# Compression from strided reads of the turned flow, queries prepared in two tiles

**Profiler page.** How to read it: one execution, slowest core, us unless ns; L and a number is a source line. 1 busy time by engine, 2 the same in 40 slices (tenths; PEclk the granted TensorE clock), 3 DMA queues, 4 the chain that set the end, 5 groups by cost and what they waited for, 6 DMA issues and landing times.

```text
span 1437.6 us, 18188 instructions
## 1 busy us (share of the span) xinstructions
PE 1301.8 (91%) x5836; PEld 891.2 (62%) x5836; DVE 968.2 (67%) x2322; ACT 547.2 (38%) x1129; POOL 363.0 (25%) x378
## 2 busy tenths in 40 slices
PE   8999999999999999999899989768887989788877
PEld 6997888877988888877685734323343535343333
DVE  4687665565677556585864787777767677777755
ACT  4553544444664444454762222222222221222221
POOL 0104000000000000012503555444444444444540
PEclk9999999999999999999999999999999999999999
DMA  9714755645415555554423999999999999999997
GB/s 361 270 59 104 227 183 184 195 175 205 147 32 184 195 184 195 170 209 154 176 112 131 421 420 421 421 421 421 421 421 421 421 421 421 422 422 421 421 421 308
DMA packets 97538, 406.90 MB, mean 283 GB/s; under 512 B 6955, under 2 KB 44524, under 8 KB 60748
## 3 DMA queue, kind: packets, MB, share of 16 engines
q0 software_dynamic: 39552, 276.60, 46.9%
q1 hardware_dynamic: 57932, 129.60, 26.4%
HBM read 404.84 MB, written 1.07 MB: 282 GB/s over the span
## 4 chain that ended last, share of the span: by engine, by line
PE 56%; DMA 22%; DVE 9%; issue 8%; ACT 2%; POOL 2%; DVEq 0%; SPq 0%; POOLq 0%; ACTq 0%
DMA uv_proj<-in_peer_uv,prob 17%; PE ps_up L825 8%; PE ps L756 7%; PE ps L757 6%; PE ps L758 6%; PE ps L937 6%; PE ps_up L827 4%; DMA arena_u<-in_peer_uv,prob 3%; PE ps_up L756 3%; PE ps_up L758 3%; PE ps_up L757 3%; PE ps L1007 2%; DMA uv_mk<-in_peer_uv,prob 2%; PE ps_up L907 1%; POOL small L1851 1%
## 5 line engine op out<-in xcount | busy, mean ns | idle before, releaser
L2085 DVE TENSOR_TENSOR w_low<-ring,w_high 128x1024 fp32r<-128x1024 f32 x140 | 165.1, 1221 | 47.0 <-ACT w_high L1334 39.9
L825 PE MATMUL ps_up<-hT_both,w_high 128*128 128x512 f32 x512 | 182.0, 398 | 0.9 <-DVE hT_both L2078 0.9
L1334 ACT ACTIVATE w_high<-ring 128x1024 fp32r<-128x1024 f32 x140 | 140.4, 1052 | 69.8 <-PE ps L758 69.8
L937 PE MATMUL ps<-arena_u,sco 128*128 128x512 f32 x256 | 124.7, 632 | 33.5 <-ACT sco L1632 33.5
L937 PE MATMUL ps<-arena_v,sco 128*128 128x512 f32 x192 | 105.3, 678 | 50.3 <-ACT sco L1632 50.3
L827 PE MATMUL ps_up<-hT_both,w_low 128*128 128x256 f32 x512 | 143.7, 281 | 0.0
L1632 ACT ACTIVATE sco<-const,prob 128x128 f32<-128x128 f32 x256 | 84.7, 391 | 150.3 <-DVE prob L2785 128.9
L1644 ACT ACTIVATE prob<-prob 128x4 f32<-128x4 f32 (+2 forms) x67 | 13.8, 206 | 322.6 <-DVE prob L2775 322.6
L937 PE MATMUL ps<-ring,sco 128*128 128x512 f32 x256 | 116.5, 604 | 17.5 <-ACT sco L1632 17.5
L1857 POOL TENSOR_SCALAR small<-small 128x1 f32<-128x1 f32 x8 | 4.3, 534 | 491.8 <-ACT arena_v L1366 491.8
L2775 DVE CUSTOM_DVE_ANT_0 arena_u<-arena_u,nat 128x1024 f32<-128x1024 f32 x64 | 78.1, 1225 | 67.7 <-DMA arena_u<-in_peer_uv,prob 67.6
(11 more groups left out here) (496 smaller groups left out, 2866.1 us busy)
## 6 DMA issues: line engine op xcount, KB each, us to landing
ring<-in_w_up SPq DMA_DIRECT2D x32, 1024.0 KB, 5.5
ring<-in_w_down SPq DMA_DIRECT2D x32, 1024.0 KB, 4.9
qkring<-in_qk_a SPq DMA_DIRECT2D x8, 1024.0 KB, 5.6
qkring<-in_qk_b SPq DMA_DIRECT2D x8, 1024.0 KB, 4.9
ring<-in_w_in SPq DMA_DIRECT2D x8, 860.0 KB, 4.8
arena_v<-in_peer_wq SPq DMA_DIRECT2D x5, 1024.0 KB, 9.0
ring<-in_w_out_a SPq DMA_DIRECT2D x4, 1024.0 KB, 14.9
ring<-in_v_b SPq DMA_DIRECT2D x4, 1024.0 KB, 5.8
```

The costliest lines, as they stand in the source:

```text
L825: pe.matmul(ps_up[:, 2 * b + fb, :].rearrange("p (a s) -> p a s", a=2), high, hT_both[:, :, c, :], start=(c == 0), stop=False, skip_group_ ...
L937: last = pe.matmul(ps[2 * t + n][:, :], diag[:, k % N_DIAG, :], slots[k][:, D + n * HALF:D + (n + 1) * HALF], start=(first and k == 0), st ...
L1334: sc.activation(w_split[pair][0][:, part], ring[:, slot, part], ACT.Copy)\
L2085: ve.tensor_tensor(w_split[pair][1][:, part], ring[:, slot, part], w_split[pair][0][:, part].bitcast(F32), ALU.subtract)\
```

**Old kernel.**

- Time before, median of three: 1439.22 us
- Profiled execution: 1439.74 us, span 1437.6 us
- Busy over the span: PE 91%, VectorE 67%, ScalarE 38%, GpSimd 25%
- Hybrid preparation, last projection product to the first copy of turned probabilities: about 672 to 707 us
- TensorE busy, 672 to 678 / 678 to 684 / 684 to 690 / 690 to 696 us: 4.02 / 5.26 / 4.44 / 4.53 us of 6
- Granted TensorE clock in 660 to 790 us: 1.00

**Task.**

```python
def compress(t, w1, w2):          # t: compression keys or values, 256 tokens x 2 groups x 64
    blk = t[:, cmp_idx] + cmp_pos[:, None, :]          # 15 blocks of 32 tokens, stride 16
    blk = blk.transpose(0, 1, 3, 2, 4).reshape(B, n_cmp, G, CMP_LEN * dk)
    return jax.nn.gelu(blk @ w1) @ w2                  # hidden width 256, then 64
kc = apply_rope(rmsnorm(compress(k_cmp, ...), kc_gain), ...)
vc = compress(v_cmp, ...)
s_c = einsum(q, kc) * scale; p_c = masked_softmax(s_c); o_c = p_c @ vc
# low-rank attention: 8 heads of 96
q = (rmsnorm(c_q, q_lora_gain) @ w_uq).reshape(B, S, H, B_QK)
kv = (rmsnorm(c_kv, kv_lora_gain) @ w_ukv).reshape(B, S, H, B_NOPE + B_V)
q, k = rmsnorm(q, q_gain), rmsnorm(k, k_gain)          # then rotation of the last 32 columns
```

**Modification.**

- The turned flow is read from PSUM by ScalarE straight into its place: each group of heads is turned apart to partitions 0 to 63, and ScalarE copies even tokens to one half of the partitions, odd ones to the other. The four transfers and GpSimd's sums are gone.
- Compression products read that copy by strides. The positions go through the same weights as 64 further products, with one column repeated 32 times. The products stand ahead of the low-rank queries, half of them ahead of the turning of the low-rank flow.
- The low-rank queries come in four parts; those of tile 1 stand after the turned heads. ScalarE copies and squares them by tile.
- VectorE does the compressed keys' normalisation first, then mean and gain of tile 0; mean, gain and scaling of the rest stand behind the compressed attention, ahead of the loop, as does the first mean of the low-rank keys.
- GpSimd's powers for the queries come in two halves, behind the one for the compressed keys.
- The first key-value product stands after the first unit's scores.

```diff
@@ TensorE
-                pe.wait_ge(sem("proj_v"), count.take("proj_v", 4))
-                pe.wait_ge(sem("proj_a"), count.take("proj_a", 4))
+                pe.wait_ge(sem("proj_v"), count.take("proj_v", 2))
+                pe.wait_ge(sem("proj_a"), count.take("proj_a", 2))
                 for a in range(2):
-                    for t in range(NT):
-                        last = pe.transpose(ps[0][:, a * S + t * P:a * S + t * P + P],
-                                            proj[:, t, C_KC + a * P:C_KC + a * P + P], ident)
+                    for g in range(2):
+                        for t in range(NT):
+                            at = C_KC + a * P + g * HD
+                            last = pe.transpose(ps[a][0:HD, g * S + t * P:g * S + t * P + P], proj[:, t, at:at + HD], ident)
                 last.then_inc(sem("flow_turned"), 1)
-                keep_turning(7, 26)
+                def flow_of(a, j):
+                    return spread(flow_x[:, a, 0, j:], (8, 32))
+                def compress(j, src, start=False, stop=False):
+                    for a in range(2):
+                        w = ring[:, slots[2 * a + j // 8], :].rearrange("p (c n) -> p c n", c=8)[:, j % 8, :]
+                        for b in range(2):
+                            group = 32 * (2 * a + b)
+                            last = pe.matmul(ps[3][group:group + 32, 0:P], src(a, j), w[:, b * P:(b + 1) * P],
+                                             start=start, stop=stop, skip_group_check=True)
+                    return last
+                pe.wait_ge(sem("proj_v"), count.take("proj_v", 2))
+                slots = [slot_of_turn() for _ in range(4)]
+                for j in range(16):
+                    compress(j, lambda a, j: spread(cmp_posT[:, j:j + 1], (0, 32)), start=(j == 0))
+                pe.wait_ge(sem("pool_cleared"), count.take("pool_cleared", 3))
+                pe.wait_ge(sem("flow_x0_ready"), count.take("flow_x0_ready"))
+                for j in range(8):
+                    compress(j, flow_of)
                 pe.wait_ge(sem("lora_ready"), count.take("lora_ready"))
...
+                for j in range(8, 16):
+                    last = compress(j, flow_of, stop=(j == 15))
+                last.then_inc(sem("hidden_done"), 1)
+                def low_rank_queries(t, n):
+                    a, z = ((0, HALF), (HALF, 768))[n]
+                    for c in range(2):
+                        last = pe.matmul(ps[4 + 2 * t + n][:, 0:z - a], loraT[:, c, t * P:(t + 1) * P],
+                                         w_uq[:, c * 768 + a:c * 768 + z], start=(c == 0), stop=(c == 1))
+                    if n:
+                        last.then_inc(sem("a_side_done"), 1)
...
-                for t in range(NT):
-                    for n, (a, z) in enumerate(((0, HALF), (HALF, 768))):
-                        for c in range(2):
-                            last = pe.matmul(ps[4 + 2 * t + n][:, 0:z - a], loraT[:, c, t * P:(t + 1) * P],
-                                             w_uq[:, c * 768 + a:c * 768 + z], start=(c == 0), stop=(c == 1))
-                    last.then_inc(sem("a_side_done"), 1)
+                low_rank_queries(0, 0)
+                pe.wait_ge(sem("hidden_done"), count.take("hidden_done"))
+                for slot in slots:
+                    pe.sem_inc(sem(f"ring{slot}_used"), 1)
+                turn[0] += 2
+                pe.wait_ge(sem("hidden_ready"), count.take("hidden_ready"))
+                pe.transpose(ps[3][:, P:2 * P], hidden_rows, ident).then_inc(sem("hidden_done"), 1)
+                low_rank_queries(0, 1)
+                pe.wait_ge(sem("hidden_ready"), count.take("hidden_ready"))
+                (the four second compression products)
...
-                (wait for the blocks, 64 compression products, release of the slots)
                 pe.wait_ge(sem("nat_ready"), count.take("nat_ready"))
                 turn_heads(range(4))
-                (hidden layer turned, second compression products)
                 pe.wait_ge(sem("mq_a"), count.take("mq_a"))
                 turn_heads(range(4, NB))
-                landed("qk1")
-                key_values(0)
+                low_rank_queries(1, 0)
                 pe.wait_ge(sem("kc_ready"), count.take("kc_ready"))
                 pe.transpose(ps[2][:, P:P + 30], kc_twice, ident[0:30, 0:30]).then_inc(sem("kc_turned"), 1)
-                keep_turning(5, 4)
+                low_rank_queries(1, 1)
...
                 scores(units[0][0], units[0][1], (0, 1))
+                pe.wait_ge(sem("mq_a"), count.take("mq_a"))
+                landed("qk1")
+                key_values(0)
                 scores(units[1][0], units[1][1], (4, 5))
@@ ScalarE
+                for a in range(2):
+                    for r in range(2):
+                        half = slice(r * HD, (r + 1) * HD)
+                        last = sc.activation(flow_x[half, a, :, :],
+                                             ps[a][0:HD, :].rearrange("p (g i r) -> p g i r", g=2, r=2)[:, :, :, r], ACT.Copy)
+                last.then_inc(sem("flow_x0_ready"), 1)
...
+                take_queries_of(0)
+                square_queries(0)
...
                 last.then_inc(sem("kcT_ready"), 1)
+                take_queries_of(1)
                 (values of the compressed blocks copied)
+                square_queries(1)
...
                 take_key_values(0)
@@ GpSimd
-            po.wait_ge(sem("flow_landed"), count.take("flow_landed", 64))
-            po.memset(blocks[:, :, :, 30:32], 0.0).then_inc(sem("blocks_ready"), 1)
-            for a in range(2):
-                for g in range(2):
-                    po.tensor_tensor(blocks[:, a, :, 15 * g:15 * g + 15], spread(flow_x[:, a, g, :], (1, 16), (8, 15)),
-                                     spread(cmp_posT, (1, 16), (0, 15)), ALU.add).then_inc(sem("blocks_ready"), 1)
-            rms(0, 16)
             po.wait_ge(sem("kc_ms_ready"), count.take("kc_ms_ready"))
             po.tensor_tensor(rstd[0:30, 0:1], var_eps[0:30, 0:1], neg_half[0:30, 0:1], ALU.pow)\
                 .then_inc(sem("kc_rms_ready"), 1)
+            rms(0, 8)
+            rms(8, 8)
@@ VectorE
-                queries = mq.rearrange("p t h n -> p (t h) n")
-                low_rank_mean(0, flat_sco)
-                then(ve.tensor_tensor(queries, queries, spread(gain_mq, (0, 16), (1, QK)), ALU.mult))
                 ve.wait_ge(sem("kcv_done"), count.take("kcv_done"))
                 (compressed keys: copy, rms, gain, rotation)
                 ve.tensor_copy(kc_twice[:, HD:P], kc).then_inc(sem("kc_ready"), 1)
-                ve.wait_ge(sem("rms_ready"), count.take("rms_ready"))
-                ve.tensor_tensor(queries, queries, spread(ms_out[:, 0:16], (1, 16), (0, QK)), ALU.mult)\
-                    .then_inc(sem("low_rank_scaled"), 1)
+                low_rank_mean(0, flat_sco[:, 0:768])
+                gain_queries(0)
...
-                low_rank_mean(16, mk_sq[:, 0:768])
+                low_rank_mean(8, flat_sco[:, 768:1536])
                 (compressed output, by tile)
                 add_bias(1, (4, 5), lambda m: causal)
+                gain_queries(1)
+                ve.wait_ge(sem("rms_ready"), count.take("rms_ready", 2))
+                queries = mq.rearrange("p t h n -> p (t h) n")
+                ve.tensor_tensor(queries, queries, spread(ms_out[:, 0:16], (1, 16), (0, QK)), ALU.mult)\
+                    .then_inc(sem("low_rank_scaled"), 1)
+                low_rank_mean(16, mk_sq[:, 0:768])
```

More of the change, by code:

```diff
@@ L271, in build @@
         sq = av[:, 0:2 * C_END].rearrange("p (t n) -> p t n", t=NT)
-        flow_x0 = av[:, 3440:3952].rearrange("p (a r i) -> p a r i", a=2, r=2)
         flow_x = av[:, 3952:4464].rearrange("p (a g i) -> p a g i", a=2, g=2)
-        blocks = av[:, 4464:5488].rearrange("p (a j n) -> p a j n", a=2, j=16)
         hidden = av[:, 7622:7750].rearrange("p (a b n) -> p a b n", a=2, b=2)
@@ L472, in _ @@
                     chunk(as_blocks(256), w1[j * D:(j + 1) * D, :].rearrange("(c p) n -> p c n", p=P))
-            sp.wait_ge(sem("flow_x0_ready"), count.take("flow_x0_ready"))
-            for g in range(2):
-                for r in range(2):
-                    sp.dma_start(flow_x[64 * r:64 * r + 64, :, g, :], flow_x0[64 * g:64 * g + 64, :, r, :])\
-                        .then_inc(sem("flow_landed"), 16)
             turn[0] += 2
@@ L1151, in hybrid_attention @@
                 landed("qk0")
-                for t in range(NT):
-                    for n, (a, z) in enumerate(((0, HALF), (HALF, 768))):
-                        for c in range(2):
-                            last = pe.matmul(ps[4 + 2 * t + n][:, 0:z - a], loraT[:, c, t * P:(t + 1) * P],
-                                             w_uq[:, c * 768 + a:c * 768 + z], start=(c == 0), stop=(c == 1))
-                    last.then_inc(sem("a_side_done"), 1)
+                low_rank_queries(0, 0)
```

(36 more changed lines are left out.)

**Predicted.** One chain through several engines sets the pace: 3.6 us of new VectorE work against 1.6 won delays the copy 2.0 us; about half a microsecond returns at unit 3, leaving 1439.2 + 1.5 = 1440.7 us, range 1437.2 to 1443.8.

**Outcome.** Run time stayed within half a per cent, up by 0.17%.

The changed kernel takes 1442.09 us, the median of 14 runs (1440.43 to 1443.72), against 1439.99 for the kernel before (14 runs). The medians are 2.1 us apart. The ratio is 1.0017, 95% interval 1.001 to 1.0024 (1.4 to 3.5 us): the change makes the kernel slower. It stands at 671.98 us in the trace before and at 670.97 in the trace after.

A forecast was written before the change was run, and what follows sets the result against it.

The forecast's parts named there:

- The direction and the time: Whole kernel: 1440.7 us, range 1437.2 to 1443.8; chances faster by over 0.2% 0.16, within 0.2% 0.56, slower 0.28.
- the likeliest case: Whole kernel: 1440.7 us, with 1.5 us of delay going through to the end.
- the front's win: Preparation up to the compressed keys' scores: no more than about 4.5 us won, from the queries' power and mean.
- the price of the clock: TensorE idling about 4 us ahead of the turned heads could lose clock; a slow-side risk without a size.
- What is lost ahead of the compressed weighing: Between compressed scores and weighing: first key-value product, about 1.9 us, and ScalarE's copy leave the weighing 1.6 us earlier.
- VectorE's new block: Ahead of the attention loop: 3.6 us of new gain, scaling and mean; first turned-probabilities copy 2.0 us later, near 709.5.
- The wait at unit 3: Attention loop, unit 3: TensorE gets back about half a microsecond of its 0.75 us wait.

**Why the prediction was right, and which of its steps were not.**

**The cause.** The change is slower because it puts 4.05 us of VectorE's work on the low-rank queries and keys right ahead of the attention loop, and TensorE's idle time there costs it the clock. Counted from the last product of the input projection, the same code in both kernels, TensorE is 3.7 us sooner at the loop. But it then waits 3.97 us for VectorE's first copy of turned probabilities, so the first weighing of values in the loop starts 0.34 us later than before. In the wait the granted clock goes from 1.00 to 0.50 and stays there for 6.8 us, which costs another 2.3 us: at the last stage, the product-key part, the kernel is 2.7 us behind. With TensorE kept busy by 32 transposes in that wait, and nothing else changed, the clock stayed at 1.00, the lag at the last stage fell from 2.7 (4.8 in a second execution) to 0.45 us and the median from 1442.59 to 1441.01. With VectorE's block also cut to the 1.7 us of the scaling, the rest done in an idle gap before, and 12 transposes in the wait that was left, the kernel was 1.84 us ahead of the one before at the last stage, at 1438.59 us. With the shorter block alone, the clock still fell, and it took 1440.70 us.

**The direction and the time** (1440.7 us, range 1437.2 to 1443.8, most likely within 0.2%) were right: 1442.09, ratio 1.0017. The time came in 1.4 us above the likeliest case; 0.8 of that is the kernel before itself, which took 1439.22 in three runs and 1439.99 in all 14. That the forecast came so near is in part luck: the front's win was put 2.1 us too low, and the price of the clock, 2.3 us or more, at nothing.

**What the front wins at the compressed scores.** Foretold at most 4.5 us, by the power and mean of the queries that leave the path, while the heads' means and rotation on VectorE "stay where they are". It was 6.6 us. From the end of the heads' rotation to the scores 4.9 us were won (it takes 4.9 instead of 9.7), near the forecast. The other 1.7 us is the rotation itself, which did not stay where it was: GpSimd's sums, which the change removes, had slowed VectorE's scaling and rotation of the heads beside them. Without them the second scaling took 0.96 us instead of 1.48, and the four products 1.54 instead of 2.71. With sums of the same shapes put back, which nothing waits for, VectorE lost 1.1 us again; that the old sums cost more is put down to their operands, which is not shown. The Trainium skill says it in "GPSIMD Engine Reference", section Specifications: GpSimd's SBUF interfaces are shared with VectorE, with contention where a VectorE instruction has two SBUF inputs. The trace agrees: these are products of two tensors in SBUF. That GpSimd is off the critical path says nothing about such a cost; it is seen only where the durations of VectorE's same instruction, with and without GpSimd's work beside it, are compared. That the win also needed the earlier compression is likely but not tested: before, TensorE was at its products until 689.5 us, 2.4 us after the heads were ready.

**What is lost ahead of the compressed weighing.** Foretold that the 4.5 us shrink to 1.6 at the weighing of the compressed values, as the first key-value product now stands between the scores and the weighing. They shrank from 6.6 to 3.7: the loss of 2.9 us was right, the start was not.

**VectorE's new block.** Foretold 3.6 us of new work (its own terms, 0.87, 1.74 and 0.88, make 3.5) against 1.6 won, the first copy of turned probabilities 2.0 us late. It is 4.05 us against 3.7, the copy 0.35 us late. The block was slightly under-sized, and the front that pays for it was worth twice as much.

**The wait at unit 3.** Foretold that TensorE, which before waited 0.75 us for VectorE's copy in unit 3 of the loop, gets half a microsecond of that back. Nothing came back: the wait is 0.75 us after too, because it follows VectorE's own mean in that unit, and VectorE is as late as TensorE. It stayed at 0.75 and 0.81 us in the two kernels with the clock held. A wait between two engines that are late together isn't slack.

**The clock.** It was named in half a sentence, as a risk of about 4 us of idle time ahead of the turned heads, and left out of the sum. That wait did not come to pass (TensorE waited 0.42 us there, since the compression's products ended just before the heads were ready). The sum itself had TensorE waiting for VectorE's copy, which by its own numbers is a wait of over 3 us between the scores and the first weighing, and gave that wait only its own length. The price was 2.3 us in one trace and 4.4 in another. By the Trainium skill, "TensorE: Matmul & The Clock Gate", Part 1, a clock gate halves the rate of an array that has been idle, from 2.4 to 1.2 GHz, and when it changes differs from run to run. The traces agree on both: 0.50 after the wait, from 2.6 us into it for 6.8 us once, and from 2.0 us into it for 13.6 us another time.

**What stays open.** The medians of the two kernels with the clock held are about 1 us above what their traces' lags would give (1441.0 where 0.45 us would be 1439.9; 1438.6 where -1.84 would be 1437.6). Some of a run's time is settled outside the part that was changed: in the seven traces the last projection product starts at 670.97 to 673.56 us, though the code up to it is the same, and the granted clock falls in each of them once or twice ahead of it and 14 to 18 times in the last stage, in the kernel before too. The latest, 673.56 us, is that of the kernel with the 32 transposes. One trace stands for each kernel, and runs of one kernel spread over 3 to 5 us, so it isn't known whether the clock also falls ahead of the loop in some executions of those two. Whether the last version is faster than the kernel before isn't shown.

**What to carry to other kernels.**

Work that is moved off one path must land in a gap of the engine that takes it, and the gap has to be read from that engine's timeline: here VectorE had 2.9 us free, up to some 5 us before the place where the work was put. Price an idle stretch of TensorE ahead of dense products twice: its length, and the half-speed stretch that may follow; transposes into a free bank that fill the wait take the second price away (2.2 to 4.3 us by the traces here, 1.6 us by the medians). And when work leaves an engine that isn't on the path, look at what its neighbour's instructions took while it ran.

**What the runs showed of the hardware that was not expected.**

- With VectorE's block shortened, TensorE waited only 1.60 us, after two waits of 0.7 to 0.8 us in the 10 us ahead, and the granted clock fell to 0.50 all the same, 0.4 us after TensorE had gone on; with 12 transposes in that wait it stayed at 1.00. In the kernel before, a wait of 1.75 us at 672 us, behind the dense projection and followed by 30 transposes, 26 of them only to keep TensorE busy, left it at 1.00.
- After the same wait of 3.97 to 3.98 us the clock fell 2.0, 2.6 and 4.6 us from the wait's start in three traces, and stayed low for 13.6, 6.8 and 10.2 us, though TensorE was busy without a pause from the first weighing on.
- VectorE's product of 128x192 from two SBUF tensors took 0.36 us alone, 0.77 us beside GpSimd's sums with strided reads, and 0.62 us beside sums of the same shape on other operands. Not all of GpSimd's work does this: the product of 128x768 took 0.96 us both alone and beside GpSimd's power on 12 columns (at 680.62 us before), and 1.48 us beside the sums.
